# Third token tile of the value units: both parts of the sample rows in one stationary, sample keys on both partition halves

### What does this kernel compute?

```python
proj = h @ p['w_in']
gq, gk, gv, gr, ga, rq, rk, rv, rg, xq, gates = jnp.split(proj, split_at, axis=-1)
...
def step(S, inp):
    qc, kc, vc, lc = inp
    b = jnp.cumsum(lc, axis=1)
    b_last = b[:, -1]
    q_dec = qc * jnp.exp(b)
    k_dec = kc * jnp.exp(-b)
    k_end = kc * jnp.exp(b_last[:, None] - b)
    scores = jnp.where(causal, jnp.einsum('bthk,bshk->bhts', q_dec, k_dec), 0.0)
    o = jnp.einsum('bthk,bhkv->bthv', q_dec, S) + jnp.einsum('bhts,bshv->bthv', scores, vc)
    S = jnp.exp(b_last)[..., None] * S + jnp.einsum('bshk,bshv->bhkv', k_end, vc)
    return S, o
```

### What was edited?

The third token tile no longer holds tokens 192 to 319. ScalarE writes a tile `hs` that has the rounded part of the 64 sample rows in columns 0 to 63 and their remaining part in columns 64 to 127 (two copies of 128x8x64 for each layer). With `hs` stationary two products are made, by the rounded and by the remaining weights, where three were made. The sample values so stand in two summands on the two partition halves of the bank. What uses them contracts over 128 partitions: the sample keys are written twice side by side by ScalarE (`ke2` for the state updates, `kd2` for the scores, four copies of 128x128 each for a layer), the masks in the constants stand on both halves, and the masked keys `kTm`, the sample updates and their mask multiplication take 128 partitions instead of 64. TensorE waits for the copies through two new semaphores. The small matmuls between the products keep their number and order.

```diff
+        hs = hh[:, :, 0:P]
+        ke2, kd2 = at(o_g + 7936, 4, P), at(o_g + 20 * T, 4, P)
...
+                act.wait_ge(hl_ready, lv * 16 + 8)
+                for j, half in enumerate((oh, ol)):
+                    nc.scalar.activation(hs[:, :, j * NS:(j + 1) * NS], half[:, 0:KT_, SEQ:T], ACT.Copy).then_inc(hs_ready, 1)
 
...
+
+                def sample_twice(two, one, p):
+
+                    nc.scalar.activation(two[:, p, :].rearrange("p (o t) -> p o t", o=2),
+                                         one[:, p, SEQ:T].rearrange("p (o t) -> p o t", o=1).to_broadcast([P, 2, NS]), ACT.Copy).then_inc(ks_ready, 1)
+
+                act.wait_ge(ke_ready, lv * 4 + 4)
+                for p in range(4):
+                    sample_twice(ke2, ke, p)
...
+                act.wait_ge(qd_ready, lv * 4 + 2)
+                for p in range(4):
+                    sample_twice(kd2, kd, p)
                 act.wait_ge(out_s["mk"], lv * 16 + 16)
...
-                        V.tensor_tensor(out=kTm[64:128, e, :].rearrange("p (b k) -> p b k", k=DK),
-                                        in0=masked(kT[64:128, p, 2, e * DK:(e + 1) * DK], 8),
-                                        in1=con[64:128, K_BM:K_BM + 8].rearrange("p (b o) -> p b o", o=1).to_broadcast([64, 8, DK]),
+                        V.tensor_tensor(out=kTm[:, e, :].rearrange("p (b k) -> p b k", k=DK),
+                                        in0=masked(kT[:, p, 2, e * DK:(e + 1) * DK], 8),
+                                        in1=con[:, K_BM:K_BM + 8].rearrange("p (b o) -> p b o", o=1).to_broadcast([P, 8, DK]),
...
 
-            def vunit(u, i, xh, xl, toks, banks, small=None):
+            def vunit(u, i, xh, xl, sample, banks, small=None):
 
                 ready(u)
                 for kk in range(2):
                     k = 2 * i + kk
                     wh, wl = whi[:, u % 4, kk * 512:(kk + 1) * 512], wlo[:, u % 2, kk * 512:(kk + 1) * 512]
-                    for a, t0 in enumerate(toks):
+                    n = 8 * kk
+                    for a, t0 in enumerate((0, P)):
                         for j, (x_, w_) in enumerate(((xh, wh), (xl, wh), (xh, wl))):
                             r = MM(banks[a][:, :], x_[:, k, t0:t0 + P], w_, start=k == 0 and j == 0, stop=k == KT_ - 1 and j == 2,
                                    skip_group_check=True)
-                            n = kk * 3 * len(toks) + 3 * a + j
-                            if small is not None and n < 17:
+                            if small is not None:
                                 small(n)
+                            n += 1
+                    if sample:
+                        for j, w_ in enumerate((wh, wl)):
+                            r = MM(banks[2][:, :], hs[:, k, :], w_, start=k == 0 and j == 0, stop=k == KT_ - 1 and j == 1,
+                                   skip_group_check=True)
+                            if small is not None:
+                                small(n)
+                            n += 1
                 r.then_inc(unit_done, 1)
...
-                    for a, t0 in enumerate(toks):
-                        r = nc.tensor.transpose(B[min(p, 2)][:, a * P:(a + 1) * P], ke[:, p, t0:t0 + P], ident)
+                    for a, keys in enumerate((ke[:, p, 0:P], ke[:, p, P:SEQ], ke2[:, p, :])):
+                        r = nc.tensor.transpose(B[min(p, 2)][:, a * P:(a + 1) * P], keys, ident)
                     r.then_inc(kt_done, 1)
 
                 for i in range(4):
-                    vunit(U_RV + i, i, oh, ol, toks, RB, lambda n: sample_values(2 * i, n))
+                    vunit(U_RV + i, i, oh, ol, True, RB, lambda n: sample_values(2 * i, n))
                     if i == 0:
                         pe.wait_ge(v_ready, lv * 6 + 3)
+                        pe.wait_ge(ks_ready, lv * 8 + 4)
                         for p in range(3):
                             turn_keys(p)
...
-                    r = MM(B[2 + j // 2][:, (j % 2 * 2 + e) * P:(j % 2 * 2 + e + 1) * P], kTm[64:128, e, j * P:(j + 1) * P],
-                           vt[64:128, p // 2, 2, h * P:(h + 1) * P], start=True, stop=True, skip_group_check=True)
+                    r = MM(B[2 + j // 2][:, (j % 2 * 2 + e) * P:(j % 2 * 2 + e + 1) * P], kTm[:, e, j * P:(j + 1) * P],
+                           vt[:, p // 2, 2, h * P:(h + 1) * P], start=True, stop=True, skip_group_check=True)
...
+                pe.wait_ge(ks_ready, lv * 8 + 8)
                 for p in range(4):
...
-                    MM(heads(C[1][:, 0:2 * NS]), kd[:, p, T - P:T], qz[:, :, SEQ:T], start=True, stop=True,
+                    MM(heads(C[1][:, 0:2 * NS]), kd2[:, p, :], qz[:, :, SEQ:T], start=True, stop=True,
...
-    c[P - NS:, K_MASK + SEQ:K_MASK + T] = (t[:, None] // DEC_SEQ == t[None, :] // DEC_SEQ) & (t[:, None] <= t[None, :])
+    tt = np.concatenate([t, t])
+    c[:, K_MASK + SEQ:K_MASK + T] = (tt[:, None] // DEC_SEQ == t[None, :] // DEC_SEQ) & (tt[:, None] <= t[None, :])
...
-    c[P - NS:, K_BM:K_BM + 8] = t[:, None] // DEC_SEQ == np.arange(8)[None, :]
+    c[:, K_BM:K_BM + 8] = tt[:, None] // DEC_SEQ == np.arange(8)[None, :]
```

More of the change, by code:

```diff
@@ L191, in build_trunk @@
         qz_ready, qz_zero = sem("padded_queries_ready"), sem("queries_padded_with_zeros")
+        hs_ready, ks_ready = sem("sample_hi_beside_lo"), sem("sample_keys_twice")
         ACT_PER, DVE_PER = PER["act"], PER["dve"]
@@ L1030, in _ @@
                 for i in range(4):
-                    vunit(U_MV + i, i, hh, hl, (0, P), B)
+                    vunit(U_MV + i, i, hh, hl, False, B)
                 unit(U_GA, oh, ol, T, (hl_ready, lv * 16))
@@ L1114, in _ @@
                 rot(1)
-                toks = (0, P, T - P)
                 pe.wait_ge(xol, lv * 5 + 3)
-                vunit(U_GV, 0, oh, ol, toks, B)
+                pe.wait_ge(hs_ready, lv * 2 + 2)
+                vunit(U_GV, 0, oh, ol, True, B)
                 pe.wait_ge(xst, lv + 1)
@@ L1122, in _ @@
                 r.then_inc(xscore, 1)
-                vunit(U_GV + 1, 1, oh, ol, toks, B)
-                vunit(U_GV + 2, 2, oh, ol, toks, B)
+                vunit(U_GV + 1, 1, oh, ol, True, B)
+                vunit(U_GV + 2, 2, oh, ol, True, B)
                 rot(2)
                 turn(4)
-                vunit(U_GV + 3, 3, oh, ol, toks, B)
+                vunit(U_GV + 3, 3, oh, ol, True, B)
                 rot(3)
```

### Where does the old version spend its time?

How to read it: one execution, slowest core, us unless ns; L and a number is a source line. 1 busy time by engine, 2 the same in 40 slices (tenths; PEclk the granted TensorE clock), 3 DMA queues, 4 the chain that set the end, 5 groups by cost and what they waited for, 6 DMA issues and landing times.

```text
span 1342.1 us, 20963 instructions
## 1 busy us (share of the span) xinstructions
PE 1280.7 (95%) x8240; PEld 1219.1 (91%) x8240; DVE 651.4 (49%) x1203; ACT 569.3 (42%) x926; POOL 710.4 (53%) x298
## 2 busy tenths in 40 slices
PE   3899998999999999999988999989999999999995
PEld 2799888989999999999968988979899999999995
DVE  5534426457386543144263542476446854412425
ACT  5363323234434554255444622334335355534542
POOL 2552333345466666666655333335336666767672
PEclk9899998989999999999988999989899999999998
DMA  8434342233344444444654343333324444444451
GB/s 305 153 117 178 135 142 95 96 130 126 110 143 143 150 147 154 146 157 142 212 186 142 121 178 126 112 128 126 98 96 145 145 151 143 157 144 155 144 193 56
DMA packets 53379, 192.11 MB, mean 143 GB/s; under 512 B 6048, under 2 KB 7328, under 8 KB 52896
## 3 DMA queue, kind: packets, MB, share of 16 engines
q1 hardware_dynamic: 43632, 159.15, 34.9%
q10 hardware_dynamic: 9648, 31.60, 6.6%
HBM read 182.20 MB, written 8.53 MB: 142 GB/s over the span
## 4 chain that ended last, share of the span: by engine, by line
PE 88%; DVE 8%; ACT 2%; issue 1%; DMA 1%; POOL 0%; DVEq 0%; SPq 0%; ACTq 0%; POOLq 0%
PE bank L944 40%; PE bank L975 30%; PE bank L988 6%; PE bank L1169 2%; DVE arena L633 1%; PE bank L1059 1%; PE bank L1072 1%; DVE arena L608 1%; PE bank L1158 1%; DVE hl L645 1%; DVE arena L815 1%; PE bank L1188 1%; DVE arena L829 1%; PE bank L1192 1%; PE bank L1181 1%
## 5 line engine op out<-in xcount | busy, mean ns | idle before, releaser
L225 POOL TENSOR_TENSOR wlo<-raw,whi 128x1024 fp32r<-128x1024 f32 x294 | 710.2, 2416 | 612.1 <-PE bank L975 341.7
L255 ACT ACTIVATE whi<-raw 128x1024 fp32r<-128x1024 f32 x294 | 310.4, 1056 | 319.5 <-PE bank L944 171.7
L975 PE MATMUL bank<-oh,whi 128*128 128x320 f32 x848 | 287.4, 339 | 18.7 <-DVE arena L747 8.5
L975 PE MATMUL bank<-ol,whi 128*128 128x320 f32 x848 | 284.5, 336 | 0.0
L975 PE MATMUL bank<-oh,wlo 128*128 128x320 f32 x848 | 283.9, 335 | 0.0
L944 PE MATMUL bank<-hh,whi 128*128 128x320 f32 x832 | 257.8, 310 | 0.1
L944 PE MATMUL bank<-hl,whi 128*128 128x320 f32 x832 | 257.1, 309 | 0.0
L944 PE MATMUL bank<-hh,wlo 128*128 128x320 f32 x832 | 257.1, 309 | 0.0
L975 PEld LDWEIGHTS bank<-oh,whi 128*128 128x128 f32 x848 | 167.9, 198 | 27.1 <-DVE ol L637 9.3
L975 PEld LDWEIGHTS bank<-oh,wlo 128*128 128x128 f32 x848 | 167.8, 198 | 3.6 <-issue 1.6
L975 PEld LDWEIGHTS bank<-ol,whi 128*128 128x128 f32 x848 | 168.0, 198 | 3.2 <-issue 0.4
(11 more groups left out here) (188 smaller groups left out, 1756.6 us busy)
## 6 DMA issues: line engine op xcount, KB each, us to landing
raw<-w SPq DMA_DIRECT2D x296, 512.0 KB, 3.2
arena<-cache_k ACTq DMA_DIRECT2D x16, 512.0 KB, 5.3
arena<-cache_v ACTq DMA_DIRECT2D x16, 512.0 KB, 4.3
arena<-st_in ACTq DMA_DIRECT2D x8, 512.0 KB, 4.4
sst_out<-arena ACTq DMA_DIRECT2D x8, 512.0 KB, 2.7
arena<-mem_in ACTq DMA_DIRECT2D x2, 1024.0 KB, 6.5
con<-consts SPq DMA_DIRECT2D x1, 1288.0 KB, 13.0
x<-x_in SPq DMA_DIRECT2D x2, 640.0 KB, 8.8
```

The lines of the kernel that those rows point to most:

```text
L225: pool.tensor_tensor(out=wlo[:, u % 2, :], in0=raw[:, u % 4, :], in1=whi[:, u % 4, :].bitcast(f32), op=ALU.subtract).then_inc(lo_ready, 1)
L255: nc.scalar.activation(whi[:, s, :], raw[:, s, :], ACT.Copy).then_inc(hi_ready, 1)
L975: r = MM(o, a, b[:, k, 0:n], start=k == 0 and i == 0, stop=k == KT_ - 1 and i == 2, skip_group_check=True)
```

### How long did it take before?

| what | value |
|---|---|
| time, median of 3 | 1342.97 us |
| profiled execution: its time, its span | 1344.02 us, 1342.1 us |
| mean granted clock of TensorE | 0.967 |
| busy in the span: TensorE, VectorE, ScalarE, GpSimd | 1280.7, 651.4, 569.3, 710.4 us |
| line 988 (value units), share of the chain that ended last | 6% |
| line 1169 (sample updates) | 128 matmul records, 272 / 373 / 580 ns (min, median, max) |
| line 1158 (chunk updates) | 128 matmul records, 270 / 273 / 275 ns |
| granted clock, 192.6 to 204.1 us (around the first sample updates) | 0.73 |
| granted clock, 228 to 233 us | 0.66 |
| TensorE idle before line 975 until VectorE's line 747 | 8.5 us in 2 waits, the longest 4.3 us |

### Faster or slower?

Faster: a run takes 3.0% less time than it did.

The changed kernel takes 1304.77 us, the median of 4 runs (1303.72 to 1304.82), against 1344.86 us for the kernel before (4 runs, 1339.02 to 1348.56). The ratio is 0.970, 95% interval 0.967 to 0.974: 3% faster. The profiled execution took 1304.82 us, its span is 1303.0 us, 39.1 us shorter than the span before.

The account below looks back on a forecast made before the run. TensorE was taken as the bound in the value and gated units, so matmul spacing sets the time. Savings of 24 + 15 + 7 us less 10 us of new waits gave 36 us: 1307 us, range 1297 to 1321.

Parts of the forecast that it names:

- The spacing: Gated units: sample updates on 128 rows follow each other at the chunk updates' 0.37 us, not 0.75 to 0.76; 24 us saved.
- The clock: Same stage, both layers: closer matmuls raise TensorE's granted clock from 0.94, taking back 15 of 22 us lost.
- The value units: 8 value units per layer each lose two 512-column matmuls, 32 in all at 0.23 us; 7 us saved.
- The wait for ScalarE's copies: Before the first gated unit TensorE waits for second sample-key copies: 7 us in two layers, plus 1.7 us of clock twice.
- The rival: Sample updates' reads and writes cause the wide spacing; 7 us saved meet 10 us of waits, 1346 us; no separate chance.
- The smaller gain: Vector work becomes the limit once TensorE is quicker, so less is gained; called likelier than ending not faster, unsized.

### Why was the prediction right, and which term was too small?

The main cause of the outcome is the change of row count on TensorE. Before, each of the 64 sample updates ran on 64 rows between two products on 128 rows and took 0.759 us of the queue with one product, where a chunk update on 128 rows took 0.37 us. The changed kernel runs them on 128 rows at 0.37 us, which saves 24.9 us, and some 16 us of clock went with the wide spacing. Put back on 64 rows with all else of the change left in (half of the sample values left out), they brought the time back to 1346.79 us. Taken to 128 rows in the kernel before, with the masked keys that they read and nothing else changed, they gave 1300.54 us against 1342.73 us.

- **The spacing, said to save 24 us from the two kinds of update in the trace before.** Right: 0.37 us measured, 24.9 us. The step from "same shape but for the rows" to "same spacing" was the one that carried the forecast. The mechanism goes further than it said: with the 64-row updates in a row, eight of them took 1.98 us, so it is the change between row counts that costs, some 0.19 us each way (half of 0.759 - 0.37), and not the 64 rows. At such a change the next weights were loaded together with their matmul, and not 0.14 us ahead of it as between two products. The Trainium skill, TensorEngine Tiling (Array Packing), Key Properties, says that a change of tiling mode, unlike a change of tile within one, drains TensorE; under Available Configurations it lists 64 rows as another mode than 128. The 0.19 us and the late weight loads agree with it.
- **The clock, said to give back 15 of 22 us.** Right in mechanism. With the rows alone changed, 16.3 us are left after the spacing (24.9 us) and a shorter wait for VectorE (1.0 us), and the granted clock around the first sample updates went from 0.73 to 1.00. That the 16.3 us are the clock is a difference and was not measured by itself. Of the clock's two levels, 1.2 and 2.4 GHz, the lower one came in or right behind all eight groups of updates of the kernel before, where TensorE's products were 0.759 us apart (0.76 or 0.88 in the 14 us from the start of each group), and six of the eight with the rows put back (1.00 in the other two); with updates on 64 rows in a row it came behind none. The 0.73 is a mean over a stretch with both levels: 1.00 from 193 to 196 us, 0.50 from 199 to 202, 1.00 again from 205. The Trainium skill, TensorE: Matmul & The Clock Gate, What's actually happening, says that the gate is set by how busy TensorE has lately been, at half or full rate and nothing between; the 0.50 and 1.00 of these stretches agree.
- **The value units, said to save 7 us by 32 matmuls fewer.** It fits, but no run took this part alone. The changed kernel with TensorE's wait for ScalarE's copies moved behind the first gated unit, which has these units, took 1291.45 us; the kernel before with the updates on 128 rows, which has the old ones, 1300.54 us. The 9.1 us between them hold the 7.4 us and what else differs, so the term was not measured by itself.
- **The wait for ScalarE's copies, said to take 7 us of waiting and 3.4 us of clock.** The place and the waiting were right: 3.60 us in each layer where 0.5 us was idle before, 6.1 us in all. The clock behind it was sized too small. The forecast took it from an idle time of 4.3 us in the kernel before, after which the clock stood at 0.66 for 5 us, 1.7 us lost in each layer. Here the whole first gated unit ran at 0.50, its chunk updates 0.69 us apart. Moving the wait behind that unit put them back at 0.37 us and took 13.3 us off, 7 us beyond the waiting, so the clock cost 3.5 us a layer and the term was 13 us, not 10.
- **The rival, 1346 us if spacing and clock stayed.** It did not come, but its sum was sound: with the updates put back on 64 rows spacing and clock did stay, and the kernel took 1346.79 us.
- **The smaller gain, said to be likelier than that rival, if vector work became the limit.** It did not come either: VectorE's multiplications of the masked keys took 8.9 us more in all, but TensorE's two waits for VectorE in the gated units fell from 8.5 to 7.5 us together.

The total came out at 1304.77 us for a forecast of 1307 us, closer than its terms deserve. As the runs have them they are 24.9 + 16.3 + 7.4 + 1.0 - 13.3 = 36.3 us (the 16.3 a difference, the 7.4 by spacing alone), where 24 + 15 + 7 - 10 = 36 us was forecast: the term that was 3 us too small was covered by slightly larger gains and by the shorter wait for VectorE, which no term had. The kernel before took 1342.73 and 1344.86 us in the two comparisons, so 38 to 40 us were gained; the 2 to 4 us beyond the sum lie within the 9 us by which its own runs differ, and have no cause shown.

### What carries over to other kernels?

Look at the row counts of small matmuls that stand between large ones: if one has 64 rows and its neighbours 128, pad it with masked rows or put all of its kind in a row; here either took 37 to 42 us off 1343. The padding is paid for on the engine that writes the padded operand, so look whether that one has room. Price what is saved at a stretch that TensorE runs thinly together with the clock that follows it: here spacing was worth 25 us and the clock some 16. And put a wait directly ahead of the first instruction that reads the data, not ahead of the unit before it: one semaphore wait ahead of the first gated unit, and not behind it, cost 13 us, half of it through the clock.

### What did the runs show of the hardware?

Twice the rows in a matmul cost nothing on TensorE: the records of the sample updates are as long on 128 rows (0.38 us for two) as those of the chunk updates, and 0.10 us shorter than on 64 rows between products (0.48 us). On VectorE twice the partitions did cost: the multiplication of the masked keys took 951 ns on 64 partitions and 1504 ns on 128. A change between 64 and 128 rows cost TensorE some 0.19 us; eight updates on 64 rows in a row took 1.98 us, about 0.25 us each. A wait of 3.60 us was followed by a unit at half clock, while a wait of 0.34 us at the same place left the clock at 1.00. One such stretch is left in all of these kernels: TensorE waits about 4 us for VectorE in the gated units of each layer (220.5 to 224.3 us of the changed kernel), and half clock comes at the end of that wait or within 2 us behind it (granted clock 0.68 from 226 to 231 us). The change has not removed it.
